# Weighted sums of values in two column halves of 64 tokens

### What does this kernel compute?

```python
s = jnp.einsum('bcqkgd,bcjkd->bckgqj', qb, kb) * (B_HEAD_DIM ** -0.5) + bias
s = jnp.where(valid[None, :, None, None, None, :], s, NEG_INF)
p = _sink_softmax(s, sinks)
o = jnp.einsum('bckgqj,bcjkd->bcqkgd', p.astype(vb.dtype), vb)
...
return (o.astype(x.dtype) * gate) @ w_out
```

### What does the change do?

Each product of `pT` and `v` is written as two: one with the first 64 columns of the stationary operand (64 tokens), into the first 64 partitions of the PSUM bank, one with the last 64, into the last 64 partitions. Operands, types, sums and buffers stay as they are.

```diff
+        token_halves = [slice(i * HD, (i + 1) * HD) for i in range(2)]
+
...
                     for k, tile in enumerate(keys_of(t)):
-                        last = nc.tensor.matmul(po[i // HB][:, col:col + HD], pT[i % 2][:, c * 2 + k, :],
-                                                v[tile][:, i // 2 * HD:(i // 2 + 1) * HD], start=(k == 0), stop=(k == 1))
+                        for half in token_halves:
+                            last = nc.tensor.matmul(po[i // HB][half, col:col + HD], pT[i % 2][:, c * 2 + k, half],
+                                                    v[tile][:, i // 2 * HD:(i // 2 + 1) * HD], start=(k == 0), stop=(k == 1))
                 last.then_inc(pv_filled, 1)
```

### Where does the old version spend its time?

The page is one execution under the profiler, slowest core; times in us unless marked ns, Lnnn a source line. Parts: engine busy times, 40 slices in busy tenths (PEclk is TensorE's granted clock), DMA queues, the critical chain, the costliest instruction groups (busy, mean ns, idle before and its releaser), DMA issues. The chain is left out here.

```text
span 1940.6 us, 39535 instructions; the slowest of 8 cores (1910.3 to 1940.6 us)
## 1 busy us (share of the span) xinstructions
PE 1637.1 (84%) x16428; PEld 1151.4 (59%) x16564; DVE 1103.8 (57%) x1970; ACT 773.6 (40%) x1346; POOL 448.5 (23%) x314
## 2 busy tenths in 40 slices
PE   5999999999669489999999999787765997799688
PEld 3555556555335377777777777777653553576554
DVE  5666766756376466666666666666444431444352
ACT  3444454433252254444454444333222321543331
POOL 1212221201036233333333333224110221000020
PEclk8999999999889699999999999898856998797799
DMA  6343333366672332222222222433336311802230
GB/s 164 126 168 126 120 124 117 129 209 193 181 230 98 110 89 78 74 82 67 78 79 89 67 89 56 118 113 106 105 120 196 110 47 54 250 12 76 88 132 19
DMA packets 134156, 217.81 MB, mean 112 GB/s; under 512 B 55142, under 2 KB 56966, under 8 KB 133980
## 3 DMA queue, kind: packets, MB, share of 16 engines
q1 hardware_dynamic: 133980, 215.28, 35.1%
HBM read 153.37 MB, written 61.88 MB: 111 GB/s over the span
## 5 line engine op out<-in xcount | busy, mean ns | idle before, releaser
L1486 ACT CAST a_tu<-a_pm 128x512 f16<-128x512 f32 x198 | 116.8, 590 | 250.0 <-PE a_pu L1298 250.0
L566 POOL TENSOR_TENSOR a_rn<-a_ss,a_minus_half 128x8 f32<-128x8 f32 x34 | 82.7, 2432 | 425.0 <-DVE a_ss L628 425.0
L702 PE MATMUL a_pk<-a_wk,a_mix_high 128*128 128x512 f32 x272 | 157.1, 578 | 15.1 <-DVE a_mix_low L592 14.5
L1618 DVE TENSOR_TENSOR a_sc<-a_psc,masks 128x512 f32<-128x512 f32 x136 | 87.6, 686 | 128.4 <-PE a_psc L1256 104.6
L1565 POOL TENSOR_TENSOR a_sc<-a_sc,masks 128x512 f32<-128x512 f32 x68 | 99.2, 1460 | 260.5 <-DVE a_sc L1618 260.5
L1296 PE MATMUL a_pm<-a_tu,a_mp 128*128 128x64 f16 x1584 | 124.6, 196 | 26.3 <-DVE a_mp L1658 26.3
L1658 DVE TENSOR_TENSOR a_mp<-a_pm,masks 128x512 f16<-128x512 f32 x198 | 128.2, 680 | 14.1 <-PE a_pm L1286 14.0
L1296 PEld LDWEIGHTS a_pm<-a_tu,a_mp 128*128 128x128 f16 x1584 | 107.5, 100 | 36.6 <-DVE a_mp L1658 31.5
L1298 PE MATMUL a_pu<-a_mp,a_tu 128*128 128x64 f16 x1584 | 124.0, 196 | 0.0
L1486 ACT CAST a_tu<-a_pu 128x512 f16<-128x512 f32 x198 | 118.5, 598 | 0.0
L1298 PEld LDWEIGHTS a_pu<-a_mp,a_tu 128*128 128x128 f16 x1584 | 105.2, 100 | 9.7
(11 more groups left out here) (337 smaller groups left out, 4533.5 us busy)
## 6 DMA issues: line engine op xcount, KB each, us to landing
factors<-a_stage SPq DMA_DIRECT2D x110, 256.0 KB, 2.4
a_wr<-in_a_w_in SPq DMA_DIRECT2D x8, 2048.0 KB, 10.2
a_xs<-in_x_tiles SPq DMA_DIRECT2D x21, 516.0 KB, 4.2
tok_b<-a_bh SPq DMA_DIRECT2D x34, 256.0 KB, 2.1
tok_k<-a_kh SPq DMA_DIRECT2D x34, 256.0 KB, 2.4
a_fac_a<-factors SPq DMA_DIRECT2D x17, 512.0 KB, 5.2
a_fac_t<-factors SPq DMA_DIRECT2D x17, 512.0 KB, 4.3
a_fac_k<-factors SPq DMA_DIRECT2D x17, 512.0 KB, 5.5
```

Source lines behind the costliest of these rows:

```text
L566: nc.gpsimd.tensor_tensor(rn[:, :], ss[:, :], minus_half[:, :].to_broadcast([P, HH]), ALU.pow).then_inc(rn_ready, 1)
L702: nc.tensor.matmul(out, high[:, j, :], w_high[:, j, cols], start=(j == 0), stop=False)
L1486: last = nc.scalar.copy(half_cols(tu[t % 2][:, group[g], i, :], b, i), src)
L1618: nc.vector.tensor_tensor(sc[:, 0:2 + t % 2:1 + t % 2, 4 * q + e:4 * q + 4:2, :], psc[e][:, :].rearrange("p (i n c) -> p n i c", i=2, n=2) ...
```

### How fast was the old version?

| what | value |
|---|---|
| median of 3 runs | 1943.01 us |
| profiled execution, its time | 1942.32 us |
| profiled execution, span of the slowest core (core 0) | 1940.6 us |
| spans of the 8 cores | 1910.3 to 1940.6 us |
| TensorE busy, share of the span | 84% |
| attention, 1706 to 1823 us: TensorE, weight loads, VectorE, ScalarE busy | 107.77, 81.53, 56.59, 50.06 us |
| granted clock in 1706 to 1746, 1746 to 1784, 1784 to 1823 us | 1.00, 0.78, 0.78 |

### Did it help?

About level: a run takes 0.4% less time than it did.

The changed kernel takes 1934.84 us in the median against 1942.15 us before, 20 runs each. The ratio is 0.996, with a 95% interval of 0.9944 to 0.9975: some 8 us less, clear of the noise and well inside 2%.

A forecast was written before the change was run, and what follows sets the result against it. TensorE was taken to set the attention's pace. Saving 8.2 us at full clock (upper bound 11 us), less 2 us given back, was put at 7 us: from about 1941 to 1934 us, range 1924 to 1945.

The forecast's parts named there:

- the saving of 0.34 us a step: Attention's weighted steps: four products take 0.47 us in place of 0.81; 24 steps save 8.2 us at the full clock.
- the spacing of such products in layer 0: Layer 0: four records, one product in two halves, follow the four before by 0.11 or 0.12 us; taken for weighted steps.
- what TensorE saves mostly reaches the end: Attention, weighted sums: TensorE sets the pace, busy 107.8 of 117 us with small waits, so most of its saving reaches the end.
- 2 us of some 9 lost to waits: Attention, above all the middle tile: TensorE comes sooner to the exponentials and turned weights; 2 us taken off, 7 us expected.
- The rival: Attention and output stage: 30 us more at low clock costs about 13 us, giving about 1947 us; no separate chance given.

### Why the predicted time was right, and the reasons for it mostly not

The forecast was 1934 us (1924 to 1945) against a measured 1934.84 us. The time came out; the sum under it did not.

**The main cause is the clock: the long stretches at half clock in the attention are gone.** In the profile before, four of sixteen falls of the granted clock in the attention lasted 17.1 us, on two of eight cores, and these two took 12 us longer for it than the other six in the mean; after, none of twelve falls lasted more than 13.7 us. Over whole cores, counting one core in one run as a core-run, the changed kernel spends 284.4 us at the low clock; the kernel before spent 293.0 and 289.3 us on the two chips on which it was run again (taken together 6.8 us more, 95% interval 4.2 to 9.3). Each us of it costs a core-run 0.47 to 0.56 us, and a line through the core-runs with 270 to 300 us gives at 285 us 1922.2 us before and 1922.7 us after: at equal clock the two kernels cannot be told apart (the difference is 0.5 us, give or take 1.1). The metric is the slowest of eight cores, so the tail counts more than the mean: the mean core gained 2.7 us, the slowest 5.7 us (1937.7 to 1932.0, both chips together). Before, 44 of 376 core-runs had a mean clock below 0.92; after, none of 120. Five of the 44 are at 0.915 or less, and some of those may come from a stretch at 0.81 outside the attention, as two cores of the profile before had it.

**Column halves in the tiles where the clock falls are enough for it; that nothing else would do is not shown.** The attention goes through three token tiles, and the clock stays full in the first. With halves in the second and third tile alone, the kernel took 1935.15 us (ratio 0.9982, 0.9966 to 0.9998); with halves in the first alone it gained nothing (1.0002, 0.9981 to 1.0023), and stretches of 17 to 27 us were back. Over all profiles, 10 of 41 falls lasted 17 us or more in kernels with full width in the second and third tile, and none of 69 in kernels with halves there. A shorter pipeline step, from one weighted sum to the next, is not needed: with one product computed twice (a step of 3.98 us) and with the halves one after the other (4.15 us), both longer than the 3.96 before, versions in halves were still faster (0.9971 and 0.9967). Two other kernels keep the rival alive that any shift of the work helps. The full-width kernel with one product computed twice (4.18 us) had nearly as little low clock as the halves, 285.4 us; what it kept was a stretch of 27 us on one core and 5 of 80 core-runs below 0.92, and its added work cost what its clock gave back (1.0012). And with all four full-width products computed twice, none of four falls lasted more than 10.2 us. Why the long stretches do not come with 64 stationary columns at a time no run here isolates; that stays open.

**The step that failed: the saving of 0.34 us a step, and 8.2 us with it.** The prediction took the spacing of such products in layer 0 (0.117 us for a product in two halves) and set a group at that spacing, 0.47 us, against 0.81 us. The spacing held: with the group of halves computed twice, the second round added 0.47 us. But in layer 0 that spacing was read in the middle of a stream of products in halves, and here each group of four stands between full-width products. Its ends cost 0.14 us inside the group and some 0.1 us in front of it and behind it, so a step got 0.08 us shorter (3.96 to 3.88 us), at most 1.9 us in 24 steps. The Trainium skill says in "TensorEngine Tiling (Array Packing)", section "Tiling Modes", under its key properties, that changing the tiling mode drains the engine. The trace agrees with a cost where full width goes over into halves: from the start of the turns to the weighted sums it is 0.58 us where it was 0.49, though no run here shows the drain itself.

**What waits take back was mis-sized too.** The prediction held that what TensorE saves mostly reaches the end, with 2 us of some 9 lost to waits; it was 1.4 of 1.9. At the full clock the wait in tile 0 rose from 1.02 to 1.25 us, the two of tile 1 from 1.20 to 1.55 and from 2.07 to 2.29, the two of tile 2 from 2.09 to 2.50 and from 0.94 to 1.16. That leaves about 0.5 us of direct gain. Cores with equal low clock agree: six cores after with 10.2 us of it in their attention took 107.9 us in the mean, the two before with as much 108.8 and 108.2.

**The clock was named, with the wrong sign.** The rival was that denser work lowers the granted clock, and would bring 1947 us. Each group did get denser, sixteen records in 0.61 us where eight took 0.81, and the core with the most low clock had 20.5 us of it in its attention where the worst before had 34.1. Before, TensorE is busy through the whole of a low stretch (17.00 of 17.00 us). The Trainium skill says in "TensorE: Matmul & The Clock Gate", Part 1, that the clock is throttled by default and that activity releases it. In the attention the windows here show 0.50 and 1.00. A full-width stream almost without gaps stayed at the low level for 17 to 27 us, and the same products in halves for at most 14, so TensorE's busy time in a profile does not tell when the clock comes back.

That 1934 us was met is thus luck of a kind: 7 us were expected of shorter work less a loss in waits, and some 0.5 us came from there; the rest came from the clock, a term that the sum had at zero.

### What carries over to other kernels?

A price read inside a stream of equal instructions holds only for a stream; a short group between instructions of another shape pays at both ends, so read the distance from the group before to the group behind. Where the granted clock is not 1.00 in the stretch that changes, work out the low-clock time of every core over several runs before adding up durations: a change of form can move it by more than the durations do. Compare it on one chip: the same kernel had 293.0 us of it on one and 289.3 on another. And where the time is that of the slowest of many cores, look at how often a core falls into the tail: here 44 core-runs of 376 were in it before and none of 120 after, and the slowest core gained 5.7 us where the mean core gained 2.7.

### What did the runs show of the hardware?

- At the full clock a float32 product with 64 stationary columns costs little more than half of one with 128: 0.90/16 = 0.056 us a record in the group with the halves one after the other, against 0.89/8 = 0.111 us in a second full-width round. The Trainium skill gives in "TensorE: Matmul & The Clock Gate", Part 2, under LDWEIGHTS, the time of a weight load in ns as its columns divided by 1.2, so an estimate from that page is 107 and 53 ns. The spacing of the records agrees with both, though no run here shows that the weight load sets it. With the two halves taking turns a record costs 0.029 us.
- The granted clock can stay at its lower level for 17 to 27 us while TensorE shows almost no idle time: 25.72 us busy of 26.00 at 0.50 in one stretch, 25.89 of 26.00 in another. This was seen on 6 of 32 cores that ran four kernels with full width in the second and third tile, and on none of 40 that ran halves there.
- A stretch of such length is not gone from the changed kernel: right behind the attention the clock stood at the low level for 17.1 us on all eight cores after, and for 17.1 or 20.5 us before. TensorE is not full there: on one core after it was busy for 6.27 of 16.90 us of it.
- The granted clock is not always one of the two levels: on two cores of the kernel before it was 0.81 for 159 us, and it does not count as half clock there.
- At the low clock the full-width group took 1.56 us to the gate's products where it takes 0.81 at the full one, and the halved one 1.05 where it takes 0.61.
